# The downward half of a feed-forward as a seven-product identity, with the sums on GpSimd

## The chip, the cores and the metric

The kernel runs on one core of a Trainium2 chip. The metric is the device time of one execution in microseconds, as the median of several runs; a profiled execution gives the trace that is read here.

## The reference, cut to what matters

One step of a two-layer encoder over 1024 prompt frames and 32 sample frames, 1056 tokens in all, with a model width of 1024. Each layer is a mixer (in layer 0 a recurrent matrix memory, in layer 1 differential attention) and then a feed-forward with an inner width of 4096, both between two RMS norms. The change is about the second product of the feed-forward:

```python
def sqrelu_mlp(x, w_up, w_down):
    return jnp.square(jax.nn.relu(x @ w_up)) @ w_down
...
        f = sqrelu_mlp(rmsnorm(x, p['g_ffn_pre'][l]), p['w_up'][l], p['w_down'][l])
        x = x + rmsnorm(f, p['g_ffn_post'][l])
```

Everything is fp32.

## The kernel before

Tokens lie along the free dimension, in three groups of 352 (`grp(g)`); channels lie on the partitions, 128 to a tile. An fp32 product is made of three matmuls in the rounded type fp32r (`three`): a factor is split into a high part (ScalarE, a copy that rounds) and a low part (VectorE, the value less its high part), and high x high, high x low and low x high are added up in a PSUM bank. The high and low parts of a weight lie in `WH` and `WL`, two slots; the raw weight in `WR`, two slots.

The upward half (`quad` on each engine) computes 26 of its 32 inner tiles in pairs as a seven-product identity: a 2 x 2 matrix of weight blocks times a 2 x 2 matrix of inputs (two halves of the depth, token groups 1 and 2) with seven block products in place of eight; group 0 is done plainly. VectorE makes the sums of the weights there. The inner rows, squared, are written to `h_s` in HBM.

The downward half (`down` on TensorE, `group` on ScalarE and VectorE) goes over the inner width in eight blocks j of 512 rows. A block is four steps d of 256 output columns; a step has two output tiles b, three token groups g and four inner tiles k, each three matmuls of 128x352. The result of each (b, g) lands in its own bank, 3 * b + g, and VectorE adds it to `Y` (L2235). The weights of a step go into slot d % 2; ScalarE makes the high part (`split_hi`, L1144) when TensorE is done with that slot, VectorE the low part (`split_lo`, L1713). The inner rows of the next block are loaded one tile per step by SyncE's queue (`load_h`) into `STG`, `SQ` and `SC`, and split by `inner_hi` (L1475) and `inner_lo` (L2191) into `HH`, `HL` for even blocks and into `XH`, `XL` for odd ones. The last block goes by token groups, so that the statistics of the norm can follow. All engines run their own instruction streams in order and wait on counting semaphores; the blocks one to six are a loop of two blocks.

GpSimd does little: it raises variances to the power of a half (L2379 and others), a few columns at a time.

In attention (layer 1) a turn of nine tiles is done for each head. TensorE's product for the next head's query is cut into six pieces of 12 matmuls (`att_fill`), and `FILL` says in which tiles of the turn they stand; `TAKE` says in which tiles VectorE takes the three results.

Of the kernel before, what the change touches and what calls it, by code (L numbers as in the profile page):

```python
# [48 lines left out]
OPS = 16 + 4 * NQ + UP  # L49
# [5 lines left out]
G_MLP = 3 * STD + 24 * FFG  # L55
# [13 lines left out]
def stream_step(nc, x_prompt, x_sample, cache_k, cache_v, state_c, state_n, state_m, w_in, b_i, b_f, g_h, w_out,  # L69
# [3 lines left out]
    with ExitStack() as ctx:  # L73
# [12 lines left out]
        XH = sb("XH", [P, KB, T], F32R)  # L86
        XL = sb("XL", [P, KB, T], F32R)
# [46 lines left out]
        with ExitStack() as sc:  # L134
            with ExitStack() as under:
                OUTB = sb("OUTB", [P, 4, D], F32, under)
            HH = sb("HH", [P, 4, T], F32R, sc)
            HL = sb("HL", [P, 4, T], F32R, sc)
            with ExitStack() as under:
                OUTA = sb("OUTA", [P, 3, D], F32, under)  # L140
            with ExitStack() as under:
                STG2 = sb("STG2", [P, 2, T], F32, under)
            MT = sb("MT", [P, 2, G], F32, sc)
            HO = sb("HO", [P, 6, G], F32, sc)
            SC = sb("SC", [P, 3, G], F32, sc)
# [48 lines left out]
        def mixed(v, kk):  # L194

            if v == 0:
                return T1H[:, kk, :], T1L[:, kk, :]
            return HH[:, kk, grp(v - 1)], HL[:, kk, grp(v - 1)]

# [114 lines left out]
        FILL = (2, 3, 4, 5, 6, 7)  # L314
        TAKE = (4, 6, 8)
# [63 lines left out]
        def _(sp):  # L379
# [27 lines left out]
            def load_mlp(l, u0):  # L407
# [43 lines left out]
                sp.wait_ge(sem("st_mm"), 9 * (NQ * l + NQ - 1) + 4)  # L451
# [9 lines left out]
                for j in range(FFG):  # L461
                    for d in range(2, 6):
                        if j + d // 4 < FFG:
                            load_down(j + d // 4, d % 4)
                        if j + 1 < FFG:
                            sp.wait_ge(sem("op_lo"), OPS * l + 16 + 4 * NQ + 4 * j + d - 1)
                            load_h(j + 1, d - 2)
# [48 lines left out]
        def _(pe):  # L516
# [109 lines left out]
            pe.wait_ge(sem("wg_lo"), 1)  # L626
            pe.wait_ge(w_lo, 1)
            pe.wait_ge(sem("x_cp"), NCH)
            pe.wait_ge(sem("gains"), 1)
# [191 lines left out]
            def quad(l, n, u0, g0, first=False):  # L821

                st_mm, st_ev, st_s, op_lo = sem("st_mm"), sem("st_ev"), sem("st_s"), sem("op_lo")
                e, c = 9 * n + 9 * NQ * l, 3 * n + 3 * NQ * l
# [59 lines left out]
            def mlp(l, u0, g0):  # L884
                ud, gd = u0 + UP, g0 + 3 * STD
                st_all = 9 * NQ * (l + 1)
# [6 lines left out]
                def down(j, odd, first=False):  # L893
                    hh, hl = inner(odd)
                    for d in range(4):
                        s = d % 2
                        pe.wait_ge(w_lo, 4 * j + (ud + 1 + d))
                        for b in range(2):
                            for g in range(NG):
                                if first and d == 0 and (b, g) in ((0, 0), (1, 1)):  # L900
                                    pe.wait_ge(sem("st_ev"), st_all - 1 + b)
                                pe.wait_ge(bank_free, 24 * j + (gd + 6 * d + 3 * b + g + 1))
                                for k in range(4):
                                    if d == 0 and b == 0 and g == 0:
                                        pe.wait_ge(sem("op_lo"), 4 * j + (OPS * l + 16 + 4 * NQ + k + 1))
# [6 lines left out]
                with pe.Fori(0, FFG // 2 - 1) as i:  # L912
                    down(2 * i + 1, 1)
                    down(2 * i + 2, 0)
                j, name = FFG - 1, ("b1", "b3")[l]
                hh, hl = inner(j)
                for g in range(NG):
                    for d in range(4):
                        for b in range(2):
# [3 lines left out]
                            pe.wait_ge(bank_free, 24 * j + (gd + i + 1))  # L923
                            for k in range(4):
                                if i == 0:
                                    pe.wait_ge(sem("op_lo"), 4 * j + (OPS * l + 16 + 4 * NQ + k + 1))
# [208 lines left out]
        def _(act):  # L1135
# [95 lines left out]
            act.activation(GN[:, :], PS[:, 2, 0:88], ACT.Copy).then_inc(sem("gains"), 1)  # L1231
            act.wait_ge(sem("gains"), 1)
# [33 lines left out]
            act.wait_ge(sem("cs_zero"), 1)  # L1266
# [139 lines left out]
            def mlp(l, u0, g0):  # L1406
# [26 lines left out]
                def keep(n, i, bank_step):  # L1433

                    act.wait_ge(st_mm, 9 * n + (9 * NQ * l + bank_step))
                    act.activation(SC[:, i, :], PS[:, 0, 0:G], ACT.Copy).then_inc(st_s, 1)

                def quad(n, first=False, last=False):
                    e = 9 * n + 9 * NQ * l
# [65 lines left out]
                def group(j, odd):  # L1505
                    for d in range(4):
                        if d == 0:
                            act.wait_ge(mm_done, 24 * j + gd)
                        inner_hi(j + 1, 1 - odd, d)
                        split_hi(d % 2, 2 * j + (ud // 2 + 1 + d // 2), 24 * j + (gd + 6 * d + 6))  # L1510
                act.wait_ge(st_mm, 9 * NQ * (l + 1))
                group(0, 0)
                with act.Fori(0, FFG // 2 - 1) as i:
                    group(2 * i + 1, 1)
                    group(2 * i + 2, 0)
                j, g1 = FFG - 1, gd + 24 * (FFG - 1)
# [190 lines left out]
        def _(dve):  # L1707
# [129 lines left out]
            def weights_lo():  # L1837
# [6 lines left out]
                    .then_inc(sem("wg_lo"), 1)  # L1844
# [9 lines left out]
            dve.wait_ge(sem("gains"), 1)  # L1854
            x_lo(0, "mix_pre0", "n0")
            dve.wait_ge(sem("x_sumsq"), NCH)
            dve.tensor_scalar(TV[:, 1, :], TV[:, 0, :], 1.0 / D, EPS, ALU.mult, ALU.add).then_inc(sem("n0_var"), 1)
# [76 lines left out]
            dve.memset(CS[:, :, :], 0.0).then_inc(sem("cs_zero"), 1)  # L1934
# [153 lines left out]
            def mlp(l, u0, g0):  # L2088
# [62 lines left out]
                def joined(n, i, bank, mm, st, ev, t, g):  # L2151

                    c = 9 * n + 9 * NQ * l
                    dve.wait_ge(st_mm, c + mm)
                    dve.wait_ge(st_s, 3 * n + (3 * NQ * l + st))
# [4 lines left out]
                def direct(n, bank, mm, t, g):  # L2160
                    dve.wait_ge(st_mm, 9 * n + (9 * NQ * l + mm))
# [25 lines left out]
                def inner_lo(j, odd, k):  # L2187

                    dve.wait_ge(sem("op_hi"), 4 * j + (OPS * l + 16 + 4 * NQ + k + 1))
# [35 lines left out]
                def group(j, odd, first=False):  # L2225
                    for d in range(4):
                        for b in range(2):
                            for g in range(NG):
                                n = 6 * d + 3 * b + g
                                dve.wait_ge(mm_done, 24 * j + (gd + n + 1))  # L2230
                                y = Y[:, 2 * d + b, grp(g)]
                                if first:
                                    dve.tensor_copy(y, PS[:, 3 * b + g, 0:G]).then_inc(bank_free, 1)
                                else:
                                    dve.tensor_tensor(y, y, PS[:, 3 * b + g, 0:G], ALU.add).then_inc(bank_free, 1)  # L2235
                            if b == 0:
                                inner_lo(j + 1, 1 - odd, d)
                        split_lo(d % 2, 4 * j + (ud + d + 3))
                group(0, 0, first=True)
                with dve.Fori(0, FFG // 2 - 1) as i:  # L2240
                    group(2 * i + 1, 1)
                    group(2 * i + 2, 0)
                j = FFG - 1
                for e in range(2):
                    split_spare(e, 4 * j + (ud + 3 + e), True)
                last_pass(("b1", "b3")[l], ("ffn_post0", "ffn_post1")[l], ("kv", None)[l], 24 * j + gd, (U_KV, None)[l])
# [126 lines left out]
        def _(pool):  # L2373
# [17 lines left out]
            pool.wait_ge(sem("n0_var"), 1)  # L2391
# [20 lines left out]

            boundary("b0")
            token_pow("b0", "x2")
            boundary("b1")
# [27 lines left out]
            token_pow("b2", "x2")  # L2443
            boundary("b3", False)
# [29 lines left out]
```

## Time and profile before

| what | value |
|---|---|
| median of 3 runs | 2713.25 us (2711.04 to 2713.88) |
| the profiled execution | 2712.47 us, span 2710.5 us |
| mean granted clock of TensorE | 0.98 |
| TensorE busy | 2592.3 us, 96% of the span, 16709 matmuls |
| VectorE busy | 1455.1 us, 54% |
| ScalarE busy | 918.3 us, 34% |
| GpSimd busy | 59.7 us, 2% |

Busy is the time in which an engine has an instruction of the program under way; PE is TensorE, PEld its weight load, DVE VectorE, ACT ScalarE, POOL GpSimd, SP SyncE. A matmul row lasts some 0.32 us while a new one starts every 0.16 us, since they are pipelined. Idle time stands in brackets or behind a bar, with what ended it.

### The profile page before, as it was taken

To read this page: it belongs to the slowest core of one execution; us is meant where nothing else is said; L and a number is where in the kernel's file an instruction comes from. 1 tells how busy PE (TensorE), PEld (TensorE's weight loads), DVE (VectorE), ACT (ScalarE), POOL (GpSimd) and SP (SyncE) were. 2 spreads that over 40 slices of the span, in tenths; PEclk is the share of its full clock that TensorE was granted. 3 is DMA by queue.
4 is the path that set the end of the run, shared out by engine and by line. 5 is a ranking of instruction groups with operands and counts; after the bars stand their busy time and mean duration, and the time that the engine had idled before them with its cause. 6 is when DMAs were issued, how large, how long until landed. Compare 5 with 4: busy or idle time off the path is not lost.

```text
span 2710.5 us, 43163 instructions
## 1 busy us (share of the span) xinstructions
PE 2592.3 (96%) x16709; PEld 2498.2 (92%) x16709; DVE 1455.1 (54%) x2543; ACT 918.3 (34%) x1720; POOL 59.7 (2%) x59
## 2 busy tenths in 40 slices
PE   8998997999999999999999899988999999999998
PEld 7998987999999999999999777767999999999997
DVE  5323664675555544448413676674576555544447
ACT  4101334444343211114223454554444433211113
POOL 0000000000000000000000000000000000000000
PEclk9999997999999999999999999989999999999999
DMA  3325552123333322221243212120123333322221
GB/s 123 98 89 136 145 133 79 40 72 102 112 96 121 114 95 94 94 86 40 90 137 98 63 51 72 48 88 24 47 67 103 100 112 102 133 95 94 94 78 65
DMA packets 290048, 246.01 MB, mean 91 GB/s; under 512 B 18504, under 2 KB 270880, under 8 KB 289936
## 3 DMA queue, kind: packets, MB, share of 16 engines
q1 hardware_dynamic: 236504, 191.10, 22.9%
q10 hardware_dynamic: 53432, 53.38, 6.0%
q8 instruction: 75, 1.23, 0.2%
q14 instruction: 37, 0.30, 0.0%
HBM read 175.65 MB, written 68.72 MB: 90 GB/s over the span
## 4 chain that ended last, share of the span: by engine, by line
PE 74%; issue 15%; DVE 6%; ACT 4%; SPq 1%; POOL 0%; DMA 0%; ACTq 0%; DVEq 0%; POOLq 0%
PE PS L521 22%; PE PS L523 22%; PE PS L522 22%; PE PS L999 3%; PE PS L1032 2%; ACT P L1641 2%; PE PS L1018 1%; DVE X L1747 1%; DVE WL L1713 1%; ACT WH L1144 1%; DVE Y L1745 1%; PE PS L951 1%; PE PS L573 1%; DVE XL L1736 0%; PE PS L1008 0%
## 5 line engine op out<-in xcount | busy, mean ns | idle before, releaser
L521 PE MATMUL PS<-XH,WH 128*128 128x352 f32 x2928 | 962.1, 329 | 20.4 <-DVE WL L1713 9.1
L523 PE MATMUL PS<-XH,WL 128*128 128x352 f32 x2928 | 944.6, 323 | 0.0
L522 PE MATMUL PS<-XL,WH 128*128 128x352 f32 x2928 | 943.9, 322 | 0.0
L521 PEld LDWEIGHTS PS<-XH,WH 128*128 128x128 f32 x2928 | 553.8, 189 | 26.0 <-DVE WL L1713 10.8
L522 PEld LDWEIGHTS PS<-XL,WH 128*128 128x128 f32 x2928 | 554.6, 189 | 0.0
L523 PEld LDWEIGHTS PS<-XH,WL 128*128 128x128 f32 x2928 | 553.4, 189 | 0.0
L1144 ACT ACTIVATE WH<-WR 128x1024 fp32r<-128x1024 f32 x180 | 191.1, 1062 | 837.7 <-PE PS L523 622.4
L1713 DVE TENSOR_TENSOR WL<-WR,WH 128x1024 fp32r<-128x1024 f32 x180 | 220.2, 1224 | 247.9 <-ACT WH L1144 247.7
L2235 DVE TENSOR_TENSOR Y<-Y,PS 128x352 f32<-128x352 f32 x288 | 149.8, 520 | 265.9 <-PE PS L523 265.9
L521 PE MATMUL PS<-HH,WH 128*128 128x352 f32 x872 | 283.4, 325 | 1.2 <-DVE HL L2191 0.8
L523 PE MATMUL PS<-HH,WL 128*128 128x352 f32 x872 | 282.4, 324 | 0.0
L522 PE MATMUL PS<-HL,WH 128*128 128x352 f32 x872 | 281.2, 322 | 0.0
L521 PEld LDWEIGHTS PS<-HH,WH 128*128 128x128 f32 x872 | 164.5, 189 | 2.7 <-DVE HL L2191 1.8
L522 PEld LDWEIGHTS PS<-HL,WH 128*128 128x128 f32 x872 | 164.0, 188 | 0.0
L523 PEld LDWEIGHTS PS<-HH,WL 128*128 128x128 f32 x872 | 163.4, 187 | 0.0
L1413 ACT ACTIVATE HO<-MT 128x352 f32<-128x352 f32 x192 | 94.3, 494 | 150.3 <-DVE MT L2097 149.4
L2335 DVE TENSOR_REDUCE AS<-PS 128x1 f32<-128x128 f32 (+5 forms) x144 | 101.6, 747 | 49.5 <-PE PS L1008 42.3
L1032 PE MATMUL PS<-VV,TT 128*128 128x128 f32 (+2 forms) x656 | 92.7, 289 | 22.1 <-DVE OC L2303 11.4
L1641 ACT ACTIVATE P<-PS,AS 128x128 f32<-128x128 f32 (+5 forms) x144 | 104.8, 737 | 17.3 <-DVE AS L2335 16.9
L1032 PEld LDWEIGHTS PS<-VV,TT 128*128 128x128 f32 (+2 forms) x656 | 83.5, 192 | 27.9 <-issue 16.1
L999 PE MATMUL PS<-KK,QQ 64*128 64x512 f32 (+3 forms) x448 | 93.5, 525 | 15.4 <-ACT P L1641 9.0
L1655 ACT ACTIVATE TT<-PS 128x512 f32<-128x512 f32 (+2 forms) x112 | 46.4, 451 | 157.5 <-PE PS L1018 157.4
(280 smaller groups left out, 3315.4 us busy)
## 6 DMA issues: line engine op xcount, KB each, us to landing
h_s<-HO SPq DMA_DIRECT2D x192, 176.0 KB, 1.9
WR<-in_w_up SPq DMA_DIRECT2D x64, 512.0 KB, 4.5
WR<-in_w_down SPq DMA_DIRECT2D x64, 512.0 KB, 3.4
STG<-h_s SPq DMA_DIRECT2D x32, 528.0 KB, 4.3
proj_s<-STG ACTq DMA_DIRECT2D x24, 528.0 KB, 2.7
WR<-in_w_in_a SPq DMA_DIRECT2D x24, 512.0 KB, 3.8
SQ<-h_s SPq DMA_DIRECT2D x16, 528.0 KB, 4.5
WR<-in_w_kv SPq DMA_DIRECT2D x16, 512.0 KB, 4.1
```

What stands on the lines that cost most here:

```text
L521: pe.matmul(out, lh, rh, start=start, stop=False, skip_group_check=skip)
L522: pe.matmul(out, lh, rl, start=False, stop=False, skip_group_check=skip)
L523: return pe.matmul(out, ll, rh, start=False, stop=stop, skip_group_check=skip)
L999: mm = pe.matmul(PS[t.f, t.bank(m, c), 0:w], QQ[r, t.hp, t.q0:t.q0 + t.L], KK[r, t.hp, t.k0 + c:t.k0 + c + w], start=True, stop=t.sample o ...
L1032: mm = pe.matmul(PS[t.f, 6, 0:P], TT[0:K, t.par, b, t.f], VV[0:K, t.hp, t.v0 + b, :], start=b == 0, stop=b == len(t.blocks) - 1)
L1144: act.activation(WH[:, s, :], WR[:, s, :], ACT.Copy).then_inc(w_hi, 1)
L1413: act.activation(HO[:, t % 6, :], MT[:, t % 2, :], ACT.Square).then_inc(h_sq, 1)
L1641: act.activation(t.first_map() if m == 0 else t.second_map(), t.score(m), ACT.Exp, bias=t.number(m), accum_out=t.total(m)).then_inc(sem("a ...
L1655: ins = act.activation(dst, src, ACT.Copy)
L1713: dve.tensor_tensor(WL[:, s, :], WR[:, s, :], WH[:, s, :].bitcast(F32), ALU.subtract).then_inc(w_lo, 1)
L2235: dve.tensor_tensor(y, y, PS[:, 3 * b + g, 0:G], ALU.add).then_inc(bank_free, 1)
L2335: dve.tensor_reduce(t.number(m), t.score(m), AX, ALU.max, negate=True).then_inc(sem("a_max"), 1)
```

## The change

Blocks one to six of the downward half (in counting from one, two to seven) of each layer use the identity for token groups 1 and 2; a step's two output tiles are the one side of the 2 x 2 matrix of weights, its two halves of the depth the other. Group 0 stays plain. The combinations of inputs and of weights are made by GpSimd (`mixes`, four of 352 columns for each of two tile pairs in a block; `weight_sums`, four of 256 columns for each step, for the next step's weights), their high parts by ScalarE and their low parts by VectorE. `DVF`, `XF` and `HF` are the raw sums; they share their memory with the low parts `DVL`, `XL` and `HL`. Partial results are copied out of a bank by ScalarE (`kept`, into three places of `RB`) while TensorE goes on adding in that bank, so that VectorE adds nine times per step to `Y`: four times from `RB`, five times from PSUM. A load of weights waits, besides, until GpSimd has read the slot, and the four loads of inner rows of a block stand together behind the mixes. In attention `FILL` and `TAKE` move one piece and one taking. Four semaphores are merged into two others.

The core of the diff:

```diff
+                def down_quad(j, odd, d, first=False):
...
+                    def product(bank, w, x, start, end=True):
+                        for kk in range(2):
+                            mm = three(PS[:, bank, 0:G], *w(kk), *x(kk), start and kk == 0, kk == 1, True)
+                        if end:
+                            mm.then_inc(st_mm, 1)
...
+                        pe.wait_ge(st_ev, e - 9)
+                    pe.wait_ge(w_lo, 4 * j + (ud + 1 + d))
...
+                    product(bank, fixed(0, 0), plain(0, 1), True)
...
+                        pe.wait_ge(st_ev, e - 7)
...
+                    product(6, fixed(0, 0), plain(0, 0), True, False)
+                    product(6, fixed(0, 1), plain(1, 0), False)
+                    pe.wait_ge(st_s, c + 1)
+                    pe.wait_ge(dn_lo, v + 1)
...
+                    product(bank, summed(1), combined(1), False)
+                    product(bank + 2, fixed(0, 1), plain(1, 1), True)
+                    pe.wait_ge(dn_lo, v + 2)
...
+                    product(bank + 1, summed(0), combined(0), True)
+                    pe.wait_ge(st_s, c + 2)
+                    pe.wait_ge(dn_lo, v + 3)
+                    product(bank, summed(2), combined(2), False)
...
+                        pe.wait_ge(st_ev, e - 2)
+                    product(7, fixed(1, 0), plain(0, 0), True, False)
+                    product(7, fixed(1, 1), plain(1, 0), False)
+                    pe.wait_ge(st_s, c + 4)
+                    product(bank, fixed(1, 1), combined(3), False)
+                    pe.wait_ge(dn_lo, v + 4)
+                    product(bank + 1, summed(3), plain(1, 2), False)
```

ScalarE's and VectorE's order within a step:

```diff
+                def down_block(j, odd, last=False):
+                    act.wait_ge(st_mm, 36 * j + (base_e - 36))
                     for d in range(4):
...
+                        kept(q, d, 0, 1, bank, -3)
...
+                            part_hi(j + 1, 1 - odd, d, 0)
+                        kept(q, d, 1, 3, bank, -6)
+                        kept(q, d, 2, 5, bank + 1, -4)
+                        kept(q, d, 0, 6, bank, 1)
+                        if not (last and d == 3):
+                            dsum_hi(j, d)
...
+                            part_hi(j + 1, 1 - odd, d, 1)
+                        act.wait_ge(st_mm, 9 * q + (base_e + 8))
+                        split_hi(d % 2, 2 * j + (ud // 2 + 1 + d // 2), None)
...
+                        split_lo((d + 1) % 2, 4 * j + (ud + d + 2))
+                        add_kept(1, 0, 1, 0)
+                        add_bank(2, 0, 0, 6)
...
+                            part_lo(j + 1, 1 - odd, d, 0)
+                        add_kept(2, 0, 2, 1)
+                        add_bank(4, 0, 1, bank + 2, 1)
+                        add_kept(3, 1, 2, 2)
+                        add_kept(4, 1, 2, 0, 5)
+                        if not (last and d == 3):
+                            dsum_lo(j, d)
+                        add_bank(7, 1, 0, 7)
...
+                            part_lo(j + 1, 1 - odd, d, 1)
+                        add_bank(8, 1, 1, bank)
+                        add_bank(9, 0, 2, bank + 1, 3)
```

GpSimd, SyncE's queue, and attention:

```diff
+                def mixes(j, odd, kk):
...
+                    pool.tensor_tensor(t1, a[:, grp(2)], a[:, grp(1)], ALU.subtract).then_inc(dn_sum, 1)
+                    pool.wait_ge(dn_sum, n + 1)
+                    pool.tensor_tensor(t2, c[:, grp(2)], t1, ALU.subtract).then_inc(dn_sum, 1)
+                    pool.wait_ge(dn_sum, n + 2)
+                    pool.tensor_tensor(t3, a[:, grp(1)], t2, ALU.subtract).then_inc(dn_sum, 1)
+                    pool.tensor_tensor(t4, c[:, grp(1)], t2, ALU.subtract).then_inc(dn_sum, 1)
...
+                        pool.wait_ge(st_mm, 9 * (4 * j + (d - 4)) + (base_e + 5))
+                    pool.tensor_tensor(s1, a21, a22, ALU.add).then_inc(dn_sum, 1)
+                    pool.wait_ge(dn_sum, n + 1)
+                    pool.tensor_tensor(s2, s1, a11, ALU.subtract).then_inc(dn_sum, 1)
+                    pool.wait_ge(dn_sum, n + 2)
+                    pool.tensor_tensor(s4, a12, s2, ALU.subtract).then_inc(dn_sum, 1)
...
+                        pool.wait_ge(st_mm, 9 * (4 * j + (d - 4)) + (base_e + 6))
+                    pool.tensor_tensor(s3, a21, a11, ALU.subtract).then_inc(dn_sum, 1)
...
+                    for d in range(4):
+                        if d in (1, 2) and not last:
+                            mixes(j + 1, 1 - odd, d - 1)
+                        if not (last and d == 3):
+                            weight_sums(j, d)
...
+                    if j + 2 < FFG:
+                        sp.wait_ge(sem("dn_sum"), first_sum(l, j) + mix_place(j, 1) + 4)
+                        sp.wait_ge(sem("op_lo"), first_h(l, j + 1) + 4)
+                        for k in range(4):
+                            load_h(j + 2, k)
...
-        FILL = (2, 3, 4, 5, 6, 7)
-        TAKE = (4, 6, 8)
+        FILL = (1, 2, 4, 5, 6, 7)
+        TAKE = (3, 6, 8)
```

## Rows read from the trace of the kernel before

Times in a timeline are us from the span's start, then the duration in us.

**Rows 1.** the page, first part: busy us, share of the span, instructions

```profile
PE 2592.3 (96%) x16709; PEld 2498.2 (92%) x16709; DVE 1455.1 (54%) x2543; ACT 918.3 (34%) x1720; POOL 59.7 (2%) x59
```

**Rows 2.** the page, fourth part: the chain that ended last, by engine

```profile
PE 74%; issue 15%; DVE 6%; ACT 4%; SPq 1%; POOL 0%; DMA 0%; ACTq 0%; DVEq 0%; POOLq 0%
```

**Rows 3.** windows: upward half, both downward halves; start:end, length, columns as named

```profile
core 0: us, PE busy (x) PEld busy (x) DVE busy (x) ACT busy (x) POOL busy (x), PEclk, DMA share, GB/s
641.00:852.00 211.00, 211.00 (x1322) 211.00 (x1322) 118.87 (x190) 84.75 (x150) 0.00 (x0) 1.00 0.34 101
936.00:1213.00 277.00, 277.00 (x1729) 277.00 (x1728) 130.51 (x193) 48.95 (x49) 0.00 (x0) 1.00 0.26 91
2362.00:2640.00 278.00, 278.00 (x1735) 278.00 (x1734) 131.21 (x194) 49.42 (x49) 0.00 (x0) 1.00 0.26 90
```

**Rows 4.** VectorE by line in the first downward half; busy, mean ns, idle before

```profile
L2235 DVE TENSOR_TENSOR Y<-Y,PS 128x352 f32<-128x352 f32 x144 | 74.9, 520 | 132.8 <-PE PS L523 132.8
L1713 DVE TENSOR_TENSOR WL<-WR,WH 128x1024 fp32r<-128x1024 f32 x25 | 30.6, 1225 | 14.6 <-ACT WH L1144 14.6
L2191 DVE TENSOR_TENSOR XL<-STG,XH 128x1056 fp32r<-128x1056 f32 x6 | 7.5, 1252 | 0.0
```

**Rows 5.** timeline of VectorE, upward half: start us, us, instruction

```profile
705.43 0.69 DVE L2141 TENSOR_TENSOR SUM<-WR 128x512 f32<-128x512 f32 x1
706.03 0.68 DVE L2143 TENSOR_TENSOR SUM<-WR,SUM 128x512 f32<-128x512 f32 x1
...
710.59 1.23 DVE L1713 TENSOR_TENSOR WL<-WR,WH 128x1024 fp32r<-128x1024 f32 x1 [0.55 <-ACT WH L1144]
711.73 0.52 DVE L2097 SCALAR_TENSOR_TENSOR MT<-PS,RB 128x352 f32<-128x352 f32 x1
```

**Rows 6.** ScalarE by line in the upward half

```profile
L1431 ACT ACTIVATE SVH<-SUM 128x512 fp32r<-128x512 f32 x40 | 23.0, 625 | 5.4 <-PE PS L523 5.4
L1144 ACT ACTIVATE WH<-WR 128x1024 fp32r<-128x1024 f32 x20 | 21.3, 1063 | 31.2 <-PE PS L523 31.2
L1436 ACT ACTIVATE SC<-PS 128x352 f32<-128x352 f32 x30 | 13.9, 465 | 38.8 <-PE PS L523 38.5
```

**Rows 7.** timelines of GpSimd at the start, and of VectorE beside the last one

```profile
1.19 0.29 POOL L2383 TENSOR_SCALAR_AFFINE_SELECT ident<-ident 128x128 f32<-128x128 f32 x1 [0.25 <-POOL ident L2381]
1.43 0.36 POOL L2385 MEMSET WGH<- 128x320 f32 x1
1.73 0.36 POOL L2386 MEMSET WGL<- 128x320 f32 x1
...
49.91 0.87 POOL L2397 TENSOR_SCALAR_AFFINE_SELECT mask<-mask 128x128 f32<-128x128 f32 x1
...
49.42 1.20 DVE L1713 TENSOR_TENSOR WL<-WR,WH 128x1024 fp32r<-128x1024 f32 x1
```

**Rows 8.** DMA issues: count, KB each, median us to landing

```profile
STG<-h_s SPq DMA_DIRECT2D x32, 528.0 KB, 4.3
```

**Rows 9.** timelines of GpSimd and of VectorE around one power of three columns

```profile
1230.93 0.85 POOL L2379 TENSOR_TENSOR TV<-TV,half 128x3 f32<-128x3 f32 x1 [650.94 <-DVE TV L1726]
1247.77 1.06 POOL L2379 TENSOR_TENSOR TV<-TV,half 128x3 f32<-128x3 f32 x1 [15.98 <-DVE TV L1726]
...
1247.61 0.51 DVE L1745 TENSOR_TENSOR Y<-Y,RB 128x352 f32<-128x352 f32 x1
```

**Rows 10.** timelines in the attention stage: TensorE, then ScalarE

```profile
1501.96 0.30 PE L1018 MATMUL PS<-ident,P 128*128 128x128 f32 x1 [1.76 <-DVE P L2315]
...
1585.37 1.02 PE L1032 MATMUL PS<-VV,TT 128*128 128x128 f32 x7 [1.70 <-DVE OC L2303]
...
1595.69 1.35 PE L999 MATMUL PS<-KK,QQ 64*128 64x512 f32 x8
...
1594.67 0.68 ACT L1641 ACTIVATE P<-PS,AS 128x512 f32<-128x512 f32 x1
```

More of the change, by code:

```diff
@@ L48 @@
 NQ = (UP - STD) // 2
-OPS = 16 + 4 * NQ + UP
+NW = 4 * (FFG - 2)
+H0 = 16 + 4 * NQ + 4
+OPS = H0 + 7 * (FFG - 2) + 4
+STEPS = 9 * (NQ + NW)
+KEPT = 3 * NQ + 4 * NW
+DSUMS = 6 * NW
 SUMS = 20 + 4 * NQ
@@ L54 @@
 G_MLP0 = G_OUT + NG * KB
-G_MLP = 3 * STD + 24 * FFG
+G_MLP = 3 * STD + 48
 G_KV = G_MLP0 + G_MLP
@@ L86, in stream_step @@
         XH = sb("XH", [P, KB, T], F32R)
+        with ExitStack() as under:
+            XF = sb("XF", [P, KB, T], F32, under)
         XL = sb("XL", [P, KB, T], F32R)
@@ L137, in stream_step @@
             HH = sb("HH", [P, 4, T], F32R, sc)
+            with ExitStack() as under:
+                HF = sb("HF", [P, 4, T], F32, under)
             HL = sb("HL", [P, 4, T], F32R, sc)
@@ new lines, in dsum_hi, with kept @@
+                def dsum_hi(j, d):
+                    dn = (d + 1) % 4
+                    for v in (1, 0, 2, 3):
+                        act.wait_ge(dn_sum, first_sum(l, j) + (sum_place(j, d) + (1, 2, 4, 3)[v]))
+                        act.activation(DVH[:, dv(v, dn), :], DVF[:, dv(v, dn), :], ACT.Copy).then_inc(dn_hi, 1)
+                def kept(q, d, slot, step, bank, freed):
+                    act.wait_ge(st_mm, 9 * q + (base_e + step))
+                    act.wait_ge(st_ev, 9 * q + (base_e + freed))
+                    act.activation(RB[:, grp(slot)], PS[:, bank, 0:G], ACT.Copy).then_inc(st_s, 1)
@@ new lines, in mlp @@
+                act.wait_ge(st_mm, base_e)
+                for d in range(4):
+                    part_hi(1, 1, d, 0)
+                    part_hi(1, 1, d, 1)
+                    if d == 3:
+                        dsum_hi(0, 3)
+                    split_hi(d % 2, ud // 2 + 1 + d // 2, gd + 6 * d + 6)
+                with act.Fori(0, FFG // 2 - 2) as i:
+                    down_block(2 * i + 1, 1)
+                    down_block(2 * i + 2, 0)
+                down_block(FFG - 3, 1)
+                down_block(FFG - 2, 0, True)
@@ L2239, in mlp, with part_lo @@
[L2239 to L2242, printed above, removed]
+                dn_hi, dn_lo, dn_sum = sem("dn_hi"), sem("dn_lo"), sem("dn_sum")
+                base_e, base_s = STEPS * l + 9 * NQ, KEPT * l + 3 * NQ
+                def part_lo(j, odd, d, i):
+                    hh, hl = inner(odd)
+                    if d == 2 and i == 1:
+                        return
+                    dve.wait_ge(sem("op_hi"), first_h(l, j) + (2 * d + i + 1 if d < 3 else 6 + i))
+                    if d < 2:
+                        k = 2 * d + i
+                        cols = slice(0, 2 * G if k < 2 else T)
+                        lo, src, hi = hl[:, k, cols], raw_h(j, k)[:, cols], hh[:, k, cols]
+                    elif i == 0:
+                        hi, lo = mixed_h(odd, d - 2)
+                        src = mixed_raw(odd, d - 2)[1]
+                    else:
+                        hi, lo = hh[:, 0:2, grp(2)], hl[:, 0:2, grp(2)]
+                        src = (XF if odd else HF)[:, 0:2, grp(2)]
+                    dve.tensor_tensor(lo, src, hi.bitcast(F32), ALU.subtract).then_inc(sem("op_lo"), 1)
@@ new lines, in mlp @@
+                for d in range(4):
+                    for b in range(2):
+                        for g in range(NG):
+                            dve.wait_ge(mm_done, gd + 6 * d + 3 * b + g + 1)
+                            dve.tensor_copy(Y[:, 2 * d + b, grp(g)], PS[:, 3 * b + g, 0:G]).then_inc(bank_free, 1)
+                        part_lo(1, 1, d, b)
+                    if d == 3:
+                        dsum_lo(0, 3)
+                    else:
+                        split_lo(d % 2, ud + d + 3)
```

235 lines of the change are left out of this document (182 added, 53 removed).

## The prediction

> **What bounds the kernel now.** I read the page's first part, then the chain, then one row of windows for each half of the feed-forward, then the rows of the engines inside the downward half. TensorE is busy 96% of the span, GpSimd 2% [rows 1], and the chain that ended last is TensorE for 74% [rows 2]. In the downward half this is starker: both windows show the matmuls filling the whole stretch, 1729 in 277 us and 1735 in 278 us, at full clock, while VectorE has 130.5 us of work and ScalarE 49 [rows 3]. So this stage costs matmuls times 277/1729 = 0.160 us, and nothing else. VectorE's rows there say the same from the other side: its 144 additions sat idle 132.8 us for TensorE [rows 4]. A block of 512 inner rows is 4 steps of 72 matmuls, 46.1 us, and VectorE works 130.5/6 = 21.8 us of that.
>
> The upward half in the same rows already runs a seven-product identity, with VectorE and ScalarE making the sums: 1322 matmuls in 211 us, 0.160 each, no hole [rows 3]. The identity itself does not cost TensorE anything here; what it needs is that sums, copies and evictions arrive in time.
>
> **What is removed.** A step (four inner tiles, 256 output columns, three token groups) had 2 x 3 x 4 x 3 = 72 matmuls. Now group 0 keeps 2 x 4 x 3 = 24, and groups 1 and 2 take seven products of 2 x 3 = 6, 42 in all: 66. Six matmuls go in each of 4 x 6 x 2 = 48 steps, 288 in all, 288 x 0.160 = **46.1 us**. That is the ceiling. A step should last 66 x 0.160 = 10.57 us instead of 11.5.
>
> **What VectorE gets per step.** Prices are from issue to issue, since back-to-back instructions overlap: 0.60 us for 512 columns, 1.14 for 1024 [rows 5], so 1.05 ns a column: 0.43 for 352, 0.33 for 256, 0.80 for 704, 1.17 for 1056. Additions rise from six to nine (3.9 us); the low part of the weights stays (1.14); four low parts of weight sums are new (1.3); the low parts of the inner rows and their mixes are 2 x 0.80 + 4 x 1.17 + 0.80 = 7.1 per block, 1.8 a step. Sum 8.1 of 10.57 us, 32.4 a block. VectorE fits, with 2.5 us to spare.
>
> **ScalarE per step**: four copies out of the banks (0.47), four high parts of sums (512 columns take 0.625, so 256 about 0.4), the weights (1.06) and some 1.6 us of inner rows [rows 6]: about 6 of 10.57. It fits.
>
> **GpSimd per step.** Each step has four weight sums of 256 columns, and two steps in four have four mixes of 352 columns. No row shows a two-input addition there. Below: a memset of 320 columns is issued every 0.30 us, 0.9 ns a column, so 0.24 and 0.33. Above: the select of 128 columns that took 0.87 us, 6.8 ns a column, so 1.74 and 2.4. Nearest is the undisturbed select, 0.24 us to the next issue for 128 columns with one input [rows 7]; a second input stream at the memset's price makes that 1.9 + 0.9 = 2.8 ns at most, since part of the 0.24 is fixed, and I take 2.5: 0.65 and 0.90 us. A block has 16 x 0.65 + 8 x 0.90 = 17.6 us of GpSimd in 42.3.
>
> By the Trainium skill (GPSIMD Engine Reference, Performance versus the Vector engine) an fp32 addition of 2048 columns takes 4497 ns on GpSimd; that would be 0.56 and 0.77, an estimate from the page, and 15.1 us a block.
>
> **Does it arrive in time?** In a step's own time the nine counted products end at 0.96, 2.88, 3.84, 4.80, 5.77, 6.73, 8.65, 9.61 and 10.57 us. GpSimd may overwrite the sums after the fifth, so from about 6.0; with 0.25 us, the gap before the first select [rows 7], for each of two waits on itself, its four sums end at 9.1. ScalarE then does two more high parts, an inner part (up to 0.97), the weights (0.97) and the next step's first copy (0.4) by 12.1; TensorE asks for that copy at 10.57 + 2.88 = 13.45. The slack is 1.3 us: GpSimd's sum may take up to 0.97 before this chain alone stops TensorE. VectorE, held until the fourth sum, does four low parts, three additions, an inner part and the next weights, and has its first kept addition done at 3.9 us of the next step; ScalarE's fourth copy needs it by 8.1. Slack 4.2 us. Loads move too: the four h rows of a block now go out together after the step-2 sums, about 31 us into a block, and the first is wanted at 44; a load lands in 4.3 us [rows 8], four in a row in about 17, and only the first is due at 44. I cost this at nothing.
>
> **The port.** The trace shows GpSimd and VectorE in each other's way. A GpSimd power took 0.85 us at 1230.93, but 1.06 at 1247.77, where a VectorE addition with both inputs in SBUF had begun 0.16 us before it and ran 0.51 [rows 9]: GpSimd waited for it to end. The select stretched from 0.29 to 0.87 in the same way [rows 7]. The other direction is not in this trace, because no GpSimd instruction before is wide.
>
> The Trainium skill (SBUF — State Buffer, Who interferes with whom) says that a VectorE instruction with two SBUF inputs and a GpSimd instruction that reads SBUF exclude each other for the whole instruction, whichever began first. The first direction agrees with the 1.06 against 0.85; no run here shows the second.
>
> Price: below, nothing, if GpSimd's work falls in VectorE's idle time and its five PSUM additions per step. Above, every GpSimd microsecond stops VectorE: 32.4 + 17.6 = 50.0 us a block, 50.0 - 42.3 = 7.7 of stall. What I take: weight sums run while VectorE mostly waits for them; the mixes are different. They start when the fourth sum is done, exactly when VectorE starts its low parts, and taking turns costs VectorE up to 4 x 0.90 = 3.6 us, inside the 4.2. But mixes come in two steps running, and the spare 2.5 leaves 1.1 us late for the second: 3.6 + 1.1 = 4.7, past the slack by 0.5; up to 1.3 more where a kept addition meets a weight sum. I take **1.0 us a block, 12 us in twelve blocks** (0 to 92).
>
> **The attention edit.** A quarter of a query unit moves from the fourth tile to the second. There TensorE idles 1.70 us (waiting for a VectorE copy), which 12 matmuls of 1.9 us fill. But the fifth tile's scores (1595.69) then wait for the fourth tile's exponentials, which end at 1595.35: only 0.3 us comes back. Zero in six turns; in the first turn 1.76 us idle [rows 10] can be filled: -1 us, between -12 (all of it filled, 6 x 1.70 + 1.76) and +1 (6 x 0.2 of overhang). Renamed semaphores keep their order and cost nothing. At the ends of the stage the first block still takes 72 matmuls a step and its sums are ready long before; the last block's weights now also wait for VectorE's last additions, under 1 us, hidden under 4 x 12 matmuls.
>
> **Sum.** The profiled execution took 2712.47 us, 2.0 over its span and 0.8 under the median. 2712.5 - 46.1 - 1 + 12 = 2677.4; with the 0.8, **2678 us**.
>
> **Rivals.** *The whole gain*: GpSimd's work falls into VectorE's holes, as the slacks of 1.3 and 4.2 us allow if its sums cost 0.55 or less. 2712.5 - 46.1 - 1 + 0.8 = 2666. For it: the up half's dense windows; against it: the 1.06 row. *The port eats it*: VectorE and GpSimd become one queue of 50.0 us a block, 3.9 over today's 46.1, 12 x 3.9 = 47 us slower, 2759. It decides from 46.1/12 = 3.84 us of stall a block, which is where 42.3 + 3.84 - 32.4 = 13.7 of GpSimd's 17.6 us fall on VectorE's working time. For it: GpSimd delayed in every row where such an addition runs; against it: VectorE still has about 18.5 us a block in which it is idle (9.9) or adds from PSUM (8.6). *GpSimd is too slow*, by the same chain without any port: a sum of 1.35 us ends 2.8 us later than reckoned, 1.5 past the slack, 48 x 1.5 = 72 us back, 2738. *The stall just cancels the gain* (about 3.8 us a block): 2712. The change cannot fail to remove the matmuls.
>
> **Chances.** My forecast, a stall of 0.3 to 3 us a block (2670 to 2702): 0.45. The whole gain: 0.30. Cancelled, within 0.2% (5.4 us, about what a measurement here tells from no change): 0.08. Port or GpSimd as the bound, slower: 0.17. Faster 0.75. Range 2661 to 2713: below it only if attention also gives most of its 12; above it lie most of the slower cases.
>
> **What would show it.** Right: 66 matmuls a step, the downward windows at 0.160 us each outside a few holes, the holes in the step after a mix step, ended by a ScalarE copy; weight sums near 0.65 us; VectorE's kept additions and low parts stretched where GpSimd runs, its PSUM additions not. Wrong: weight sums over 1 us; holes in every step; VectorE never idle in a block; or no hole at all.

## The result, and the profile after

The changed kernel takes 2695.23 us (median of four runs, 2694.5 to 2697.5), the kernel before 2713.57 beside it: a ratio of 0.9939, 95% interval 0.9927 to 0.995. It is faster by 18.3 us by the medians (16.6 by the ratio, 13.6 to 19.8 by its interval) where 35 were forecast (from the median of 2713.25 to 2678). The profiled execution took 2694.93 us, its span 2692.9.

The page's first part, after, against [rows 1]:

```profile
PE 2550.8 (95%) x16421; PEld 2448.6 (91%) x16421; DVE 1691.1 (63%) x2915; ACT 1092.2 (41%) x2140; POOL 369.6 (14%) x347
```

The 288 matmuls are gone (16709 to 16421). Windows after: the upward half, then 265 and 260 us of each downward half, against [rows 3] (columns: start:end, length, busy us and instructions of each engine, granted clock, DMA share, GB/s):

```profile
641.00:852.00 211.00, 211.00 (x1322) 211.00 (x1322) 118.98 (x190) 84.84 (x151) 0.00 (x0) 1.00 0.34 101
930.00:1195.00 265.00, 252.54 (x1551) 247.57 (x1550) 240.41 (x365) 128.66 (x245) 142.53 (x132) 1.00 0.25 85
2340.00:2600.00 260.00, 247.99 (x1529) 244.27 (x1528) 236.07 (x358) 128.40 (x244) 136.21 (x128) 1.00 0.25 88
```

The upward half has not moved. The downward half has holes: at the pace of [rows 3], 1729 matmuls in 277 us, a stretch of 265 us holds 1654, and here are 1551. The missing 103 are 16.5 us. The kernel before with the attention edit alone holds exactly 1654 in 930 to 1195. I use this count, matmuls short of 1654 in 930 to 1195, for every kernel below. VectorE, 130.5 us of 277 before, is busy 240.4 of 265.

The waits of TensorE in that stretch, and the wait of ScalarE's copies for VectorE (engine, line, waited for: us in total, times, longest):

```profile
PE PS L572 <- ACT RB L1662: 11.4, 11, 1.7
PE PS L572 <- DVE DVL L2435: 0.7, 2, 0.5
...
ACT RB L1662 <- DVE Y L2446: 32.1, 15, 3.5
```

TensorE waits for ScalarE's copies out of the banks (RB), as predicted, and these copies wait for VectorE's additions, which must have read a place of RB before it is written again. VectorE by line, against [rows 4]:

```profile
L2446 DVE TENSOR_TENSOR Y<-Y,RB 128x352 f32<-128x352 f32 x92 | 67.8, 737 | 1.8 <-ACT RB L1662 0.6
L2435 DVE TENSOR_TENSOR DVL<-DVF,DVH 128x256 fp32r<-128x256 f32 x93 | 56.9, 671 | 16.6 <-POOL DVF L2698 16.6
L2446 DVE TENSOR_TENSOR Y<-Y,PS 128x352 f32<-128x352 f32 x112 | 55.1, 511 | 0.0
L1896 DVE TENSOR_TENSOR WL<-WR,WH 128x1024 fp32r<-128x1024 f32 x23 | 30.5, 1325 | 2.8 <-issue 2.8
```

The additions of a kept copy (Y<-Y,RB: both inputs in SBUF) and those out of a bank (Y<-Y,PS) have the same size. The second kind takes 511 ns, the first 737. VectorE hardly idles: 21 us in these rows, 16.6 of it for GpSimd's sums. [Rows 4] had 132.8 of idle on the additions alone.

Timelines after, around the second of two mix steps: GpSimd (with the first mix of all on top), VectorE, then ScalarE and TensorE (start us, duration us):

```profile
901.13 0.95 POOL L2675 TENSOR_TENSOR XF<-STG 128x352 f32<-128x352 f32 x1 [318.87 <-DMA SQ<-h_s]
...
1095.00 1.23 POOL L2675 TENSOR_TENSOR XF<-STG 128x352 f32<-128x352 f32 x1
1096.31 1.12 POOL L2677 TENSOR_TENSOR XF<-SC,XF 128x352 f32<-128x352 f32 x1
1097.51 0.99 POOL L2679 TENSOR_TENSOR XF<-STG,XF 128x352 f32<-128x352 f32 x1
1098.46 1.13 POOL L2680 TENSOR_TENSOR XF<-SC,XF 128x352 f32<-128x352 f32 x1
...
1102.48 0.73 POOL L2693 TENSOR_TENSOR DVF<-DVF,WR 128x256 f32<-128x256 f32 x1
1103.29 1.58 POOL L2695 TENSOR_TENSOR DVF<-WR,DVF 128x256 f32<-128x256 f32 x1
...
1096.54 3.67 DVE L2435 TENSOR_TENSOR DVL<-DVF,DVH 128x256 fp32r<-128x256 f32 x4
1100.12 0.51 DVE L2446 TENSOR_TENSOR Y<-Y,PS 128x352 f32<-128x352 f32 x1
...
1102.59 1.71 DVE L1896 TENSOR_TENSOR WL<-WR,WH 128x1024 fp32r<-128x1024 f32 x1
1104.22 1.04 DVE L2446 TENSOR_TENSOR Y<-Y,RB 128x352 f32<-128x352 f32 x1
...
1095.08 0.72 ACT L1656 ACTIVATE DVH<-DVF 128x256 fp32r<-128x256 f32 x2 [1.96 <-POOL DVF L2698]
1105.35 0.46 ACT L1662 ACTIVATE RB<-PS 128x352 f32<-128x352 f32 x1 [3.42 <-DVE Y L2446]
...
1098.20 0.42 PE L572 MATMUL PS<-XH,DVH 128*128 128x352 f32 x1 [0.75 <-ACT RB L1662]
1105.87 0.43 PE L572 MATMUL PS<-XH,WH 128*128 128x352 f32 x1 [1.64 <-ACT RB L1662]
```

Undisturbed, a mix takes 0.95 us and a weight sum 0.73. VectorE's four low parts (DVL) take 3.67 us beside the four mixes; in the fence of the mixes that only write, below, beside nothing, the same four take 1.43. Six microseconds later both lose: a weight sum of 1.58 us beside the weights' low part of 1.71 (1.22 undisturbed). VectorE is still behind in the step after the mixes, and there it meets the weight sums as well.

The two holes of this pair end two chains. The one at 1105.87 is the path of the prediction: TensorE waits 1.64 us for a copy, and the copy 3.42 us for VectorE's late kept addition (1104.22). The one at 1098.20, 0.75 us, stands behind the weight sums: ScalarE, which works in order, waited 1.96 us for the fourth of them, and so came late to the next step's first copy. Of the 11.4 us, seven waits with 8.9 us are of the first kind, four with 2.5 us of the second.

By the Trainium skill (SBUF — State Buffer, Who interferes with whom) a VectorE instruction with two SBUF inputs and a GpSimd instruction that reads SBUF exclude each other, whichever began first. These rows agree and show the second direction, which the kernel before could not: VectorE's 3.67 against 1.43. Its additions out of PSUM stay at 511 ns.

### The profile page after: what moved, and what is told of

It reads as the page before. It is cut to its first block, busy times and chain, and to the rows that moved or that the text cites. A ratio compares the mean times of both kernels' runs of the same rounds, so it can differ in the third digit from the quotient of the medians.

```text
span 2692.9 us, 44807 instructions
## 1 busy us (share of the span) xinstructions
PE 2550.8 (95%) x16421; PEld 2448.6 (91%) x16421; DVE 1691.1 (63%) x2915; ACT 1092.2 (41%) x2140; POOL 369.6 (14%) x347
## 4 chain that ended last, share of the span: by engine, by line
PE 65%; issue 18%; DVE 10%; ACT 4%; POOL 2%; DMA 1%; SPq 1%; ACTq 0%; DVEq 0%; POOLq 0%
PE PS L572 19%; PE PS L574 18%; PE PS L573 18%; PE PS L1125 3%; PE PS L1158 2%; DVE Y L2446 2%; DVE WL L1896 2%; PE PS L1144 2%; ACT P L1824 1%; DVE DVL L2435 1%; DVE X L1930 1%; DVE Y L1928 1%; PE PS L1077 1%; PE PS L1134 1%; DVE HL L2427 1%
## 5 line engine op out<-in xcount | busy, mean ns | idle before, releaser
L572 PE MATMUL PS<-XH,WH 128*128 128x352 f32 x2736 | 902.5, 330 | 39.3 <-ACT RB L1662 17.6
L574 PE MATMUL PS<-XH,WL 128*128 128x352 f32 x2736 | 883.9, 323 | 0.0
L573 PE MATMUL PS<-XL,WH 128*128 128x352 f32 x2736 | 882.7, 323 | 0.0
L572 PE MATMUL PS<-HH,WH 128*128 128x352 f32 x584 | 189.8, 325 | 1.2 <-DVE HL L2374 0.8
L574 PE MATMUL PS<-HH,WL 128*128 128x352 f32 x584 | 188.7, 323 | 0.0
L573 PE MATMUL PS<-HL,WH 128*128 128x352 f32 x584 | 188.4, 323 | 0.0
L1662 ACT ACTIVATE RB<-PS 128x352 f32<-128x352 f32 x192 | 88.6, 462 | 194.5 <-PE PS L574 130.7
L2446 DVE TENSOR_TENSOR Y<-Y,RB 128x352 f32<-128x352 f32 x192 | 137.4, 716 | 8.3 <-ACT RB L1662 5.8
L2435 DVE TENSOR_TENSOR DVL<-DVF,DVH 128x256 fp32r<-128x256 f32 x192 | 117.9, 674 | 34.7 <-POOL DVF L2698 34.7
L572 PEld LDWEIGHTS PS<-HH,WH 128*128 128x128 f32 x584 | 109.8, 188 | 2.7 <-DVE HL L2374 1.8
```

The source lines that it names most:

```text
L572: pe.matmul(out, lh, rh, start=start, stop=False, skip_group_check=skip)
L573: pe.matmul(out, lh, rl, start=False, stop=False, skip_group_check=skip)
L574: return pe.matmul(out, ll, rh, start=False, stop=stop, skip_group_check=skip)
L1662: act.activation(RB[:, grp(slot)], PS[:, bank, 0:G], ACT.Copy).then_inc(st_s, 1)
L2435: dve.tensor_tensor(DVL[:, dv(v, dn), :], DVF[:, dv(v, dn), :], DVH[:, dv(v, dn), :].bitcast(F32), ALU.subtract)\
L2446: dve.tensor_tensor(y, y, src, ALU.add).then_inc(st_ev, 1)
```

## The experiments

Ratios are to the kernel before, run on the same chip; "short" is the count of missing matmuls in 930 to 1195.

| kernel | us | ratio (95%) | short |
|---|---|---|---|
| changed | 2695.2 | 0.9939 (0.9927 to 0.995) | 103 |
| changed, again | 2694.4 | 0.9941 (0.9927 to 0.9954) | 103 |
| attention edit alone | 2706.3 | 0.9987 (0.9978 to 0.9996) | 0 |
| mixes only write | 2661.3 | 0.9817 (0.9802 to 0.9832) | 0 |
| weight sums only write | 2658.2 | 0.9805 (0.979 to 0.982) | 0 |
| mixes on VectorE | 2671.3 | 0.9859 (0.9844 to 0.9875) | 25 |
| the same, again | 2668.2 | 0.984 (0.9827 to 0.9853) | 25 |
| ... and one weight sum | 2675.3 | 0.9865 (0.985 to 0.9881) | 42 |
| ... and two weight sums | 2668.5 | 0.9842 (0.9829 to 0.9856) | 33 |
| all sums on VectorE | 2678.6 | 0.9878 (0.9863 to 0.9893) | 62 |
| mixes spread over three steps | 2683.7 | 0.99 (0.9885 to 0.9915) | 61 |

**The attention edit alone.**

```
-        FILL = (2, 3, 4, 5, 6, 7)
-        TAKE = (4, 6, 8)
+        FILL = (1, 2, 4, 5, 6, 7)
+        TAKE = (3, 6, 8)
```

> The kernel before, with only the attention part of the change (the turns at which the fill work stands). The prediction priced it at 1 us gained, between a gain of 12 and a loss of 1. In the trace of the changed kernel attention had gained 4.4 to 5.9 us on the kernel before. If that is the attention edit itself: 2707 to 2709. If it came from elsewhere (the stage starts in another place of some pattern): 2711 to 2713.

It gained 3.9 us by the medians (2710.2 before on that chip), 1.1 to 6.0 by the interval: a little under what the trace of the changed kernel had shown, and by the medians more than the prediction's 1. TensorE's largest waits in 1490 to 1940, before:

```profile
PE PS L1032 <- DVE OC L2303: 11.4, 7, 1.7
PE PS L999 <- ACT P L1641: 9.0, 13, 1.8
```

and with the edit alone:

```profile
PE PS L999 <- ACT P L1641: 21.2, 20, 1.8
...
PE PS L1032 <- DVE OC L2303: 2.0, 2, 1.6
```

The waits moved as the prediction said: the copies' 9.4 us went, the exponentials' grew by 12.2, so the steady turns win nothing there. What it did not foresee is in windows of TensorE before (start:end, length, busy and matmuls, granted clock, DMA share, GB/s):

```profile
1625.00:1640.00 15.00, 13.39 (x90) 0.89 0.30 90
1715.00:1730.00 15.00, 13.39 (x87) 0.89 0.30 88
```

and with the edit:

```profile
1625.00:1640.00 15.00, 13.33 (x96) 1.00 0.30 90
1715.00:1730.00 15.00, 13.33 (x94) 1.00 0.37 113
```

Two stretches at a granted clock of 0.89 are at 1.00 with the edit, with 96 and 94 matmuls in place of 90 and 87. The 0.89 is a mean: the clock fell near the lower of its two levels (1.2 and 2.4 GHz), to 0.52 and 0.63 of full speed in 1629 to 1633, at the end of TensorE's wait for a copy (OC). The 16 matmuls behind that wait took 3.65 us, and behind the same wait of the next turn 2.02, both before the edit:

```profile
1629.01 3.65 PE L1032 MATMUL PS<-VV,TT 128*128 128x128 f32 x16 [1.61 <-DVE OC L2303]
...
1674.30 2.02 PE L1032 MATMUL PS<-VV,TT 128*128 128x128 f32 x16 [1.69 <-DVE OC L2303]
```

From one turn's start to the next the traces show 43.7 us with and without the edit, and 45.2 in the two turns where the clock fell: 1.5 us each. The first turn, with its wait of 1.76 us [rows 10], is 1.5 us shorter with the edit. In none of the eleven profiles of kernels with the edit is a stretch of 15 us between 1520 and 1760 under 1.00. Of the kernel before there is one profile; four other turns there have the wait and no fall, and so no run tells why the clock fell.

**What in the downward half stalls.** After the profile three theories stood: the mixes and VectorE's low parts hold each other up (A); the mixes' length delays the weight sums behind them on GpSimd (B, the rival without a port); the weight sums and VectorE's kept additions hold each other up (C).

Mixes that only write (the combinations of the inputs are left out):

```
-                    pool.tensor_tensor(t1, a[:, grp(2)], a[:, grp(1)], ALU.subtract).then_inc(dn_sum, 1)
-                    pool.wait_ge(dn_sum, n + 1)
-                    pool.tensor_tensor(t2, c[:, grp(2)], t1, ALU.subtract).then_inc(dn_sum, 1)
...
+                    pool.tensor_tensor(t[:, 0:4], a[:, 2 * G:2 * G + 4], a[:, G:G + 4], ALU.subtract)
+                    pool.memset(t[:, 4:T], 0.0).then_inc(dn_sum, 1)
...
```

> The changed kernel, with GpSimd's four subtractions of a mix step replaced by memsets with a 4-column subtraction ahead of each (the mixed inputs are left out, so four of the seven products multiply zeros or raw values). GpSimd is busy about as long as before in that step: by its 0.36 us for a memset of 320 columns some 3.8 us, against 3.8 for four mixes at 0.94; but it hardly reads SBUF. Theory A, the mixes and VectorE's low parts hold each other up: the low parts of the mix steps fall back from about 1.16 to 0.41 us, the holes of a block (0.9 and 1.85 us on TensorE) go, and the time comes to 2667 to 2675. Theory B, the mixes' own length delays the weight sums behind them: the holes stay, 2690 to 2696. Theory C, the weight sums against VectorE's kept additions and low parts are what costs: holes shrink by less than half, 2685 to 2692.

Its window, VectorE's lines, and timelines of GpSimd and VectorE:

```profile
930.00:1195.00 265.00, 264.78 (x1654) 264.50 (x1653) 214.13 (x383) 136.24 (x254) 134.77 (x172) 1.00 0.27 93
```

```profile
L2446 DVE TENSOR_TENSOR Y<-Y,RB 128x352 f32<-128x352 f32 x96 | 59.7, 622 | 10.8 <-ACT RB L1662 10.3
...
L2435 DVE TENSOR_TENSOR DVL<-DVF,DVH 128x256 fp32r<-128x256 f32 x96 | 34.3, 420 | 29.5 <-POOL DVF L2698 29.5
```

```profile
899.86 0.20 POOL L2675 TENSOR_TENSOR XF<-STG 128x4 f32<-128x4 f32 x1 [319.22 <-DMA SQ<-h_s]
...
1085.31 1.65 POOL L2679 TENSOR_TENSOR XF<-STG 128x4 f32<-128x4 f32 x1
...
1085.25 1.22 DVE L1896 TENSOR_TENSOR WL<-WR,WH 128x1024 fp32r<-128x1024 f32 x1
1086.38 0.52 DVE L2446 TENSOR_TENSOR Y<-Y,RB 128x352 f32<-128x352 f32 x1
...
1102.60 1.43 DVE L2435 TENSOR_TENSOR DVL<-DVF,DVH 128x256 fp32r<-128x256 f32 x4 [1.43 <-POOL DVF L2698]
```

No matmul is short, though GpSimd is busy 134.8 us against 142.5. B falls: GpSimd's length alone stops nothing. The low parts are back at 420 ns, and VectorE idles for the sums again (29.5 against 16.6). The kept additions still meet the weight sums (622 ns). The time is 6 us under A's range. The 4-column subtraction shows the waiting bare: 0.20 us alone, 1.65 where VectorE's two instructions of 1.22 and 0.52 ran, until the second ended.

Weight sums that only write (the sums are left out):

```
-                    pool.tensor_tensor(s1, a21, a22, ALU.add).then_inc(dn_sum, 1)
...
+                        pool.tensor_tensor(out[:, :, 0:4], x[:, :, 0:4], y[:, :, 0:4], ALU.add)
+                        pool.memset(out[:, :, 4:P], 0.0).then_inc(dn_sum, 1)
```

> The changed kernel, with each of GpSimd's weight sums replaced by an addition of 8 columns and a memset of the rest (the sums of weights are left out, so four of the seven products multiply by zero). GpSimd is then some 0.5 us a sum instead of 0.73, and hardly reads SBUF there; the mixes stay. Theory A (mixes against low parts start the delay): the low parts of the mix steps stay at about 1.16, the holes shrink by a third to a half since VectorE's later operations run undisturbed: 2680 to 2690. Theory B (GpSimd's length): GpSimd gains about 1 us a step, the holes of 0.9 and 1.85 us lose about that: 2675 to 2683. Theory C (weight sums against kept additions and low parts): the holes go, 2667 to 2675.

Its window and VectorE's lines:

```profile
930.00:1195.00 265.00, 265.00 (x1657) 265.00 (x1656) 234.97 (x384) 138.10 (x257) 103.89 (x224) 1.00 0.27 93
```

```profile
L2435 DVE TENSOR_TENSOR DVL<-DVF,DVH 128x256 fp32r<-128x256 f32 x96 | 64.0, 728 | 6.4 <-POOL DVF L2693 6.4
...
L2446 DVE TENSOR_TENSOR Y<-Y,RB 128x352 f32<-128x352 f32 x96 | 50.1, 521 | 12.6 <-ACT RB L1662 11.8
```

Here the low parts still take turns with the mixes (728 ns), and yet nothing is short. The kept additions are back at 521. The time is 9 us under the lowest of the ranges, that of C. So A and C, set up as alternatives, were both wrong as such: either kind of turns fits into VectorE's slack alone, and taking either away is enough. It is the two together that do not fit.

**Mixes moved to VectorE**, two or four in a step, weight sums left on GpSimd:

```
+                        if d == 1 and not last:
+                            mixes(j + 1, 1 - odd, 0, 2)
+                        if d == 2 and not last:
+                            mixes(j + 1, 1 - odd, 1, 0)
...
+                        if d == 0 and not last:
+                            mixes(j + 1, 1 - odd, 0, 1)
```

> The changed kernel with the mixes moved from GpSimd to VectorE (two at a time in three of the four steps), the weight sums left on GpSimd. VectorE then has 32.4 + 8 x 0.435 = 35.9 us of undisturbed work in a block of 42.3. Theory A (mixes against low parts): no mixes left on GpSimd, so no holes after a mix step, 2667 to 2675. Theory B (GpSimd's length): also gone, since its sums no longer stand behind mixes, 2667 to 2675. Theory C (weight sums against VectorE's operations with two SBUF inputs): those collisions stay in every step, and VectorE has 3.5 us less of slack: 2685 to 2705.

and again beside the runs that follow:

> The kernel of the run with the mixes on VectorE once more, beside the three that go on from it. The same gain on the kernel before again: a ratio of 0.984 to 0.988.

The first of the two, its window and one line of VectorE:

```profile
930.00:1195.00 265.00, 264.01 (x1629) 260.28 (x1628) 244.17 (x421) 135.33 (x254) 97.11 (x92) 1.00 0.28 93
```

```profile
L2468 DVE TENSOR_TENSOR Y<-Y,RB 128x352 f32<-128x352 f32 x96 | 65.8, 686 | 4.1 <-ACT RB L1667 2.9
```

It is some 22 to 27 us faster than the changed kernel (the ratios differ by 0.0080 and 0.0101, of 2711 us), as A and B had it, and with the two-sum version below the fastest that leaves nothing out. VectorE is given more work, and TensorE has 25 matmuls short instead of 103. The kept additions still meet the weight sums (686 ns).

**More of the sums on VectorE.** One, two, or all four weight sums of a step, on top of the mixes; for the first:

```
-                    pool.tensor_tensor(s3, a21, a11, ALU.subtract).then_inc(dn_sum, 1)
...
+                            op = dve.tensor_tensor(s3, a21, a11, ALU.subtract)
```

> The kernel with the mixes on VectorE, with one of the four weight sums of a step (the third, which needs no other) on VectorE too. In the run with the mixes on VectorE about 0.65 us a block was still lost. Theory, one queue of GpSimd's work and VectorE's operations that take two operands from SBUF: four sums a block leave it at 0.73 us each and come back at some 0.36, so it is 1.5 us shorter; the loss falls to 0 to 0.3 a block, a ratio of 0.981 to 0.985. Rival, VectorE itself is what is full by now (35.9 + 1.5 = 37.4 us of 42.3): the loss grows, 0.987 to 0.990.

> The same with two of the four weight sums on VectorE. The queue theory: 3 us a block shorter, the loss is gone, 0.980 to 0.984. Rival, VectorE is full (38.9 of 42.3 us, with four mixes in one step): 0.988 to 0.995.

> All sums on VectorE, GpSimd has nothing to do in the downward half. VectorE has 35.9 + 16 x 0.36 = 41.7 us of undisturbed work in a block of 42.3, and in the step with four mixes more than the step is long. The queue theory: nothing takes turns, but VectorE is as full as TensorE; a loss of 0.5 to 2 us a block, 0.984 to 0.992. Rival, a sum made on VectorE waits there for its own results through ScalarE's copies, with TensorE behind it: over 2 us a block, 0.992 or more.

Their windows, in this order, from three kernels:

```profile
930.00:1195.00 265.00, 260.09 (x1612) 257.61 (x1611) 251.22 (x443) 135.40 (x255) 67.20 (x69) 1.00 0.27 93
```

```profile
930.00:1195.00 265.00, 261.22 (x1621) 259.14 (x1620) 248.72 (x468) 135.48 (x255) 44.29 (x46) 1.00 0.27 91
```

```profile
930.00:1195.00 265.00, 258.65 (x1592) 255.97 (x1591) 251.46 (x512) 134.89 (x256) 0.00 (x0) 0.99 0.26 91
```

and, of the last, VectorE by line:

```profile
L2501 DVE TENSOR_TENSOR Y<-Y,RB 128x352 f32<-128x352 f32 x96 | 49.7, 518 | 5.1 <-ACT RB L1672 5.1
L2490 DVE TENSOR_TENSOR DVL<-DVF,DVH 128x256 fp32r<-128x256 f32 x96 | 34.2, 418 | 0.0
```

The queue theory missed the first: taking a sum off GpSimd made it slower than the mixes alone (42 short; runs of 2672 to 2678 us beside 2667 to 2669), between what theory and rival gave and nearer the rival. The second is where the mixes alone were by its median (runs of 2667 to 2674, the profiled one the slowest). With all on VectorE the kept additions and low parts have their undisturbed lengths (518, 418 ns), and VectorE is busy 251.5 of 265 us. Still, that kernel, which does not use GpSimd there at all, beats the change by some 16 us.

In these three the holes have another path, the one that the rival in the last expectation named. ScalarE, in order, waits for the sum that now stands late in VectorE's order, 41.4 us in 24 waits in the first kernel, and comes late to the next step's first copy. The total, and one such wait with the hole behind it:

```profile
ACT DVH L1670 <- DVE DVF L2486: 41.4, 24, 9.9
...
1039.33 0.73 ACT L1670 ACTIVATE DVH<-DVF 128x256 fp32r<-128x256 f32 x2 [2.41 <-DVE DVF L2486]
...
1042.45 0.43 PE L583 MATMUL PS<-XH,DVH 128*128 128x352 f32 x1 [1.18 <-ACT RB L1676]
```

Why one moved sum costs more than two stays open: the second kernel's total of such waits is nearly the same (38.4 us). One candidate is that the moved sum takes 690 ns on VectorE in the first kernel, beside GpSimd's three, and 414 in the second.

**Mixes spread over three steps**, still on GpSimd and ahead of the weight sums:

```
-                        if d in (1, 2) and not last:
-                            mixes(j + 1, 1 - odd, d - 1)
+                        if d < 3 and not last:
+                            for kk, parts in (((0, (1, 2, 3)),), ((0, (4,)), (1, (1, 2))), ((1, (3, 4)),))[d]:
+                                mixes(j + 1, 1 - odd, kk, parts)
```

> The changed kernel, with GpSimd's eight mixes of a block spread three, three and two over the first three steps, where they stood four and four in the second and third; they still stand ahead of the step's weight sums, on GpSimd. A step lasts 10.56 us; in a mix step GpSimd's turns with VectorE's two-operand work were 4 x 0.94 + 4 x 0.73 = 6.7 us, now 5.7 at most. Theory, a step overflows by what the turns exceed its slack and the next gets no slack to take it back: the loss of 2.7 us a block falls to about 1.2 to 1.7, 2680 to 2688, a ratio of 0.989 to 0.992. Rival, only the block's total counts (VectorE carries its delay from step to step): the loss stays, 0.993 to 0.995. Third, the additional turns in the first step, behind a block's first copies, cost as much as they save: also 0.993 to 0.996.

> The changed kernel once more, beside the run with its mixes spread: a ratio of 0.993 to 0.995 as before.

```profile
930.00:1195.00 265.00, 259.90 (x1593) 254.22 (x1592) 250.08 (x376) 132.73 (x252) 150.38 (x132) 1.00 0.26 89
```

61 short instead of 103, as the theory had it: the same work, GpSimd even busier (150.4 us), and 11 us less time. How many turns fall in one step counts beside their total.

## Why the prediction was right and wrong

**Right.** The direction and the ceiling: 288 matmuls fewer at the old pace. The kernels without a hole, those whose mixes or weight sums only write, are 49 and 52 us faster than before by the medians, against 46.1 and the attention's 3.9. GpSimd's undisturbed prices: 0.73 and 0.95 us measured, 0.65 and 0.90 taken, and far from the 1.35 of the rival in which GpSimd is too slow. The place, in the main: holes behind mix steps, ended by a ScalarE copy, with kept additions and low parts stretched and PSUM additions not. The time lies inside the forecast's 2670 to 2702 because that allowed a stall of up to 3 us a block.

By the Trainium skill (GPSIMD Engine Reference, Performance versus the Vector engine) the estimate was 0.56 and 0.77; the rows, 0.73 and 0.95, are 30% and 23% above it.

**Wrong: the stall of 1.0 us a block.** By the medians 46.1 + 3.9 - 18.3 = 31.7 us went to it, 2.6 us in each of twelve blocks (2.8 by the ratio; the trace's last block of the first half, which makes no mixes, has no hole); the stretch's 103 missing matmuls, 16.5 us in about six blocks, say the same. The step that failed is "weight sums run while VectorE mostly waits for them". Their turns with VectorE's kept additions were named, with up to 1.3 us a block, of which some 0.5 can be in the 1.0 (the other 0.5 is the overrun of the slack). They took 3.5: 16 kept additions a block at 737 ns against 518 undisturbed, and with weight sums that only write they are at 521. The low parts took 16 x (671 - 418) = 4.0 us more, which the prediction's two times 3.6 covered.

The prediction followed one mix step's delay against the slack of 4.2 us, carried 1.1 into the next, and stopped there. But a VectorE that is late has its two-operand work fall on the weight sums, and there it loses again what it had to catch up with; even where it was on time, beside mixes that only write, the kept additions took 622 ns. The weight sums lose as well: in the stretch one took 1.10 us on average (100.8 us in 92), over the 0.97 that the prediction gave as the most that its first chain bears. That is the chain of the smaller holes. By itself it costs little: with the mixes on VectorE a weight sum takes 1.07 us, and TensorE's waits are 0.8 us in all.

What the prediction had in hand was a count for the whole block. Of VectorE's 32.4 us its 20 PSUM additions, 8.6 us, take no turns; 23.8 remain. With GpSimd's 17.6 that is 41.4 us in a block of 42.3, and 43.1 at measured prices (16 x 0.73 + 8 x 0.95 = 19.3). It used the count only against the rival of 50.0 us, in which the PSUM additions take turns too, as 18.5 us of room for 17.6, and did not ask what so little room does to its own sum.

By the same count the kernel with the mixes on VectorE has 23.8 + 3.5 + 11.7 = 39.0 and little short; mixes that only write, 35.5 beside their short subtractions, and none. The spread run, with 43.1 like the change and 42 matmuls fewer short, shows that the count is not the whole of it. Nor does it order the kernels with sums on VectorE: one and two moved sums give about 37.5 and 36.0 (0.36 us a sum on VectorE, as reckoned before these runs) and lose more than the 39.0, by the path through ScalarE. With all sums there no turns are left, and VectorE's own work is reckoned at 41.7 of 42.3.

**Wrong by 3 us: the attention edit**, -3.9 measured for -1. It lay inside the bounds that were given, and the waits went as told; the two turns with the fallen clock, 1.5 us each, were no part of the reckoning.

## What to carry over

Where two engines take turns, add up over a whole period only the work that takes turns, with measured prices, and compare it with the period, even when every single step's slack looks sufficient. Here 43.1 us in 42.3 lost 2.6 us a block, or 1.6 when spread over the steps; 39.0 lost 0.7; 35.5 lost nothing. Then move work to the engine on which its turn is shortest: a mix took 0.44 us of VectorE's time from its start to the next one's, in the run with all sums there, and from GpSimd it lengthened a low part by 0.56 (3.67 against 1.43 for four). Stop before that engine is itself full, and look at who waits for the moved result, and where it stands in the order: three kernels here lost by that and not by the turns.

## Of the hardware, unexpected

The size of a GpSimd instruction does not say how long it waits: a subtraction of 4 columns took 0.20 us alone and 1.65 beside two VectorE instructions with both inputs in SBUF. In the run with all sums on VectorE, where GpSimd was silent, VectorE's low parts and kept additions had their undisturbed lengths (418 and 518 ns), though VectorE was busy for 95% of the stretch; so the lengthening comes from the other engine's work and not from VectorE's own density.
